# Sample attention of a decoder step: scan in rows, turned weights, a third set of page buffers

## The diff under test

The softplus, the sums over later positions and the exponential are done with (head, query) on the partitions and 512 positions along the row: VectorE scans the row backwards. Then the finished weights are turned (four transposes), the value products of the four pages are summed in PSUM, 32 rows for every four heads, and two transposes turn the output. The new tokens' share of the sum goes into a bias per request (bias_new). The page buffers get a third set, in the ring of weight panels (raw, and halves of w_hi and w_lo), so two panels of w_out_b (AHEAD_O) are loaded ahead in place of three; a third follows near the end. Request 1's keys are turned earlier. In layer 0 the sample rows v_out are made after the first tile and in four pieces between the tiles, and two panels are scaled earlier (EARLY).

```diff
+AHEAD_O = 2
+EARLY = 2
...
         at = [x1_base]
         vt = place("vt", [P, 2, T], F32, at)
+        at = [x1_base + size([P, KT, T]) - size([NS, E_A])]
+        lng_bc = place("lng_bc", [NS, E_A], F32, at)
         ws_nat = place("ws_nat", [P, NG, P], F32, at)
         params = place("params", [N_COL, P], F32, at)
-        lng_bc = place("lng_bc", [NS, E_A], F32, at)
+        at = [at_x1[0] - size([NS, E_A])]
         lnb_bc = place("lnb_bc", [NS, E_A], F32, at)
         assert at[0] <= at_x1[0]
 
@@ -261,8 +265,8 @@
         kp = place("kp", [P, KT, PAGES * P], F32, ats)
         kpage1 = place("kpage1", [P, PAGES, D], F32, ats)
         vpage1 = place("vpage1", [P, PAGES, D], F32, ats)
-        at_s = [max(at[0], ats[0] + size([NS, NH, NS]) + size([P, NP, QZ]) + size([P, NP, 2, NS]) +
-                    3 * size([NS, NH, NS]))]
+        at_s = [max(at[0], ats[0] + 4 * size([NS, NH, NS]) + size([P, NP, QZ]) + size([P, NP, 2, NS]) +
+                    size([P, PAGES, P]) + size([P, PAGES * DH]) + size([NS, NB, P]) + size([P, NB]))]
         at_s0 = at_s[0]
 
         kts = place("kts", [P, NP, NS], F32, at_s)
@@ -281,15 +285,29 @@
         xs_n = place("xs_n", [NS, NH, NS], F32, ats)
         as_n = place("as_n", [NS, NH, NS], F32, ats)
         ws_n = place("ws_n", [NS, NH, NS], F32, ats)
-        z_row = place("z_row", [P, PAGES * P], F32, new)
-        sp_b = place("sp_b", [P, PAGES, HQ], F32, new)
-        ws_b = place("ws_b", [P, PAGES, HQ], F32, new)
-        o_row = place("o_row", [P, D], F32, new)
-        assert new[0] <= ats[0] and PAGES * P == NH * NS
+        absz_b = place("absz_b", [P, PAGES * P], F32, new)
+        wr_b = place("wr_b", [P, PAGES * P], F32, new)
+        relz_b = place("relz_b", [P, PAGES * P], F32, new)
+        assert new[0] + size([NS, NH, NS]) == ats[0] and PAGES * P == NH * NS
+        wts_b = place("wts_b", [P, PAGES, P], F32, ats)
+        o_row = place("o_row", [P, PAGES * DH], F32, ats)
+        sp_rows = place("sp_rows", [NS, NB, P], F32, ats)
+        bias_new = place("bias_new", [P, NB], F32, ats)
         assert ats[0] <= at_s0
         at = [x1_base]
-        kpage = [place("kpage0", [P, PAGES, D], F32, at), kpage1]
-        vpage = [place("vpage0", [P, PAGES, D], F32, at), vpage1]
+        kpage0 = place("kpage0", [P, PAGES, D], F32, at)
+        vpage0 = place("vpage0", [P, PAGES, D], F32, at)
+        assert END_B % SLOTS == 0 and SLOTS == PAGES and KT * P == D
+        half = size([P, 2, KT, P])
+        kpage2 = place("kpage2", [P, PAGES, D], F32, [raw_at])
+        vpage2 = [place(f"vpage2{n}", [P, 2, D], F32, [raw_at + size([P, SLOTS, KT, P]) * (n + 1) + half])
+                  for n in range(2)]
+        kpage = [[t[:, g, :] for g in range(PAGES)] for t in (kpage0, kpage1, kpage2)]
+        vpage = [[t[:, g, :] for g in range(PAGES)] for t in (vpage0, vpage1)]
+        vpage.append([vpage2[g // 2][:, g % 2, :] for g in range(PAGES)])
+        SET = [0, 2, 1, 0, 2, 1, 0, 1]
+        TURN = [0, 0, 0, 1, 1, 1, 2, 2]
+        assert len(SET) == NB
...
+            def next_keys(b):
+
+                sp.wait_ge(keyed, (max(c for c in range(b) if SET[c] == SET[b]) + 1) * KEYS)
+                load_keys(b)
+
+            def next_values(b):
+
+                sp.wait_ge(v_full, max(c for c in range(b) if SET[c] == SET[b]) + 1)
+                load_values(b)
...
             sp.wait_ge(panel_done, END_B + SLOTS)
             load_keys(0)
             load_values(0)
+            sp.wait_ge(lo_made, END_B + AHEAD_O)
+            load_keys(1)
+            load_values(1)
             sp.wait_ge(turn_read, 2 * NP + 4)
             sp.dma_start(k_sample.rearrange("b q h d -> (b q) (h d)"), ks_nat[:, :]).then_inc(ks_out, 16)
             sp.dma_start(v_sample.rearrange("b q h d -> (b q) (h d)"), vs_nat[:, :]).then_inc(out_done, 16)
             sp.wait_ge(o_lo, NP)
             sp.wait_ge(kv_out[0], 16 * NP)
             sp.wait_ge(kv_out[1], 16 * NP)
-            load_keys(1)
-            load_values(1)
-            for b in range(2, NB + 1):
-                if b < NB:
-                    sp.wait_ge(keyed, (b - 1) * KEYS)
-                    load_keys(b)
-                if b > 2:
-                    sp.wait_ge(v_full, (b - 2) * 2)
-                    load_values(b - 1)
+            load_keys(2)
+            load_values(2)
+            next_keys(3)
+            next_keys(4)
+            next_values(3)
+            next_keys(5)
+            next_values(4)
+            next_keys(6)
+            next_values(5)
+            next_values(6)
+            next_keys(7)
+            load(w_out_b_v[:, :, AHEAD_O * P:(AHEAD_O + 1) * P])
+            next_values(7)
...
+            def sample_row(c):
+
+                cs = slice(c * (E_A // 4), (c + 1) * (E_A // 4))
+                if c == 0:
+                    pool.wait_ge(vout_step, 1)
+                pool.tensor_tensor(v_out[:, cs], v_out[:, cs], lng_bc[:, cs], ALU.mult).then_inc(vout_step, 1)
+                pool.wait_ge(vout_step, c + 2)
+                pool.tensor_tensor(v_out[:, cs], v_out[:, cs], lnb_bc[:, cs], ALU.add).then_inc(vout_done, 1)
...
+                        if peeled is not None:
+                            sample_row(peeled * 2 + k)
+
+                if hf == 0:
+                    turn(0)
+                    turn(1)
...
+                if layer == 0:
+                    for _ in range(EARLY):
+                        scale_next()
...
+                if first:
+                    nc.scalar.activation(v_out[:, :], v_nat[0:NS, QB, :], ACT.Identity, bias=ln_s[0:NS, 3, QB:QB + 1],
+                                         scale=ln_s[0:NS, 2, QB:QB + 1]).then_inc(vout_step, 1)
...
             def logs_b(b):
 
-                act.wait_ge(zs_full, b + 2)
-                nc.scalar.activation(sp_b[:, :, :].rearrange("p g n -> p (g n)"), zb[0][:, 0:PAGES * HQ], ACT.Abs)\
-                    .then_inc(act_step, 1)
-                logs_s(sp_b[:, :, :].rearrange("p g n -> p (g n)"))
+                act.wait_ge(zrow_full, b + 1)
+                nc.scalar.activation(absz_b[:, :], ob[0][:, :], ACT.Abs, bias=bias_row[:, 0:1]).then_inc(abs_done_s, 1)
+                act.wait_ge(abs_done_s, b + 1)
+                nc.scalar.activation(absz_b[:, :], absz_b[:, :], ACT.Exp, scale=-1.0).then_inc(act_step, 1)
+                ah.step()
+                act.wait_ge(act_step, ah.now())
+                nc.scalar.activation(absz_b[:, :], absz_b[:, :], ACT.Ln, bias=1.0).then_inc(logs_done, 1)
+
+            def weights_b(b):
+
+                act.wait_ge(left_s, b + 1)
+                if b == 0:
+                    act.wait_ge(biased, 1)
+                else:
+                    act.wait_ge(w_turned_s, b)
+                nc.scalar.activation(wr_b[:, :], relz_b[:, :], ACT.Exp, bias=bias_new[:, b:b + 1])\
+                    .then_inc(exps_done, 1)
+
+            def rows_b(b):
+
+                act.wait_ge(v_full, b + 1)
+                if b > 0:
+                    act.wait_ge(os_full, b + 1)
+                nc.scalar.activation(o_row[:, :], ob[1][:, 0:PAGES * DH], ACT.Copy).then_inc(v_read, 1)
 
             def step_s(b):
 
-                act.wait_ge(afters_done, b + 2)
-                nc.scalar.activation(ws_b[:, :, :].rearrange("p g n -> p (g n)"), zb[0][:, 0:PAGES * HQ], ACT.Exp)\
-                    .then_inc(exps_done, 1)
+                if b + 1 < NB:
+                    logs_b(b + 1)
                 if b + 2 < NB:
                     keys_out(b + 2, 0)
-                act.wait_ge(v_full, 2 * b + 1)
-                if b > 0:
-                    act.wait_ge(os_full, b + 1)
-                nc.scalar.activation(o_row[:, 0:512], zb[1][:, :], ACT.Copy).then_inc(v_read, 1)
+                rows_b(b)
                 if b + 1 < NB:
-                    logs_b(b + 1)
+                    weights_b(b + 1)
                 if b + 2 < NB:
                     keys_out(b + 2, 2)
...
-            def turn_logits(b):
-
-                pe.wait_ge(zrow_read, b + 1)
-                used = ident[:, :].rearrange("p (j c) -> p j c", c=QZ)[:, :, 0:NH]
+            def turn_weights_s(b):
+
+                pe.wait_ge(exps_done, b + 2)
                 for g in range(PAGES):
-                    mm = pe.matmul(zb[0][:, g * HQ:(g + 1) * HQ], z_row[:, g * P:(g + 1) * P], used,
-                                   start=g == 0, stop=False, skip_group_check=True)
-                mm.then_inc(zs_full, 1)
-
-            def after_s(b):
-
-                pe.wait_ge(softs_done, b + 2)
-                z = zb[0][:, 0:PAGES * HQ]
-                zv = z.rearrange("p (g n) -> p g n", g=PAGES)
-                sn = sp_n[:, :, b * NQ:(b + 1) * NQ]
+                    mm = pe.transpose(zb[0][:, g * P:(g + 1) * P], wr_b[:, g * P:(g + 1) * P], ident[:, :])
+                mm.then_inc(w_turned_s, 1)
+
+            def values_s(b):
+
+                pe.wait_ge(wts_done_s, b + 1)
```

(205 more changed lines are left out.)

53 lines of the change are left out of this document (27 added, 26 removed).

## The computation

```python
def stick_breaking(q, k, v, bias, q_pos, k_pos):
    ...
        z = jnp.einsum('bqhd,bkhd->bhqk', qi.astype(jnp.float32), k32) * scale + bias32
        mask = (k_pos[None, :] < pi[:, None])[None, None]
        log_1mb = jnp.where(mask, jax.nn.log_sigmoid(-z), 0.0)
        after = lax.cumsum(log_1mb, axis=3, reverse=True) - log_1mb
        w = jnp.where(mask, jnp.exp(jax.nn.log_sigmoid(z) + after), 0.0)
        return jnp.einsum('bhqk,bkhd->bqhd', w, v32)
...
past_k = cache_k[page_table].reshape(n_seq, n_pages * PAGE_SIZE, N_HEADS, HEAD_DIM)
past_v = cache_v[page_table].reshape(n_seq, n_pages * PAGE_SIZE, N_HEADS, HEAD_DIM)
```

## Baseline

| what | before |
| --- | --- |
| time, median of 3 (lowest to highest) | 1089.46 us (1089.18 to 1092.33) |
| the profiled execution, time / span | 1088.64 / 1086.9 us |
| TensorE busy, share of the span | 1033.2 us, 95% |
| VectorE / ScalarE / GpSimd busy | 593.6 / 431.5 / 230.4 us |
| mean granted TensorE clock | 0.961 |
| first request's sums to last request's outputs | 847 to 955 us |
| key copy out of PSUM, 128x1024: ScalarE / VectorE | 1.02 / 1.22 us |
| 128x512 elementwise step: ScalarE (PSUM, exp) / VectorE (PSUM) | 0.69, 0.71 / 0.75 us |
| TensorE's wait at the mixer's first tile, for ScalarE | 4.4 us |
| ScalarE step on v_out (32x2048) ahead of that tile | 2.09 us |

### Profiler output for the unedited kernel

One profiled execution on the slowest core, in us unless ns is written; L12 is line 12 of the kernel. 1 busy time (PEld: TensorE's weight loads), 2 busy tenths in 40 slices (PEclk: granted clock), 3 DMA queues, 4 the chain that ended last, 5 costly groups with the idle time before them and its releaser, 6 DMA issues.

```text
span 1086.9 us, 20219 instructions
## 1 busy us (share of the span) xinstructions
PE 1033.2 (95%) x7960; PEld 950.8 (87%) x7960; DVE 593.6 (55%) x821; ACT 431.5 (40%) x654; POOL 230.4 (21%) x196
## 2 busy tenths in 40 slices
PE   6999989999999999999999999999968999899996
PEld 6889979999999999999888888888846766689996
DVE  6544454444334446665658887788773333256634
ACT  5111144443123333332256657766672322223411
POOL 2000042221022222525522222230001000014231
PEclk8999989999999999999999999999976899889998
DMA  9322212223222233322122222322145777603202
GB/s 258 98 78 78 77 40 77 77 77 107 83 86 80 80 90 89 94 79 78 58 78 59 83 73 81 90 60 77 39 175 214 257 271 276 214 21 98 59 1 83
DMA packets 148268, 111.28 MB, mean 102 GB/s; under 512 B 3971, under 2 KB 138259, under 8 KB 148115
## 3 DMA queue, kind: packets, MB, share of 16 engines
q1 hardware_dynamic: 148210, 110.49, 33.0%
HBM read 103.53 MB, written 6.95 MB: 102 GB/s over the span
## 4 chain that ended last, share of the span: by engine, by line
PE 90%; DVE 5%; ACT 2%; issue 1%; DMA 1%; POOL 0%; DVEq 0%; SPq 0%; ACTq 0%; POOLq 0%
PE acc L1154 65%; PE acc L1457 2%; PE ob_pair L1381 2%; PE ob_pair L1310 2%; PE zb_pair L1515 2%; PE zb_pair L1279 1%; PE ob_pair L1471 1%; PE acc L1367 1%; PE acc L1356 1%; PE zb_pair L1356 1%; PE zb_pair L1506 1%; PE zb_pair L1367 1%; PE zb_pair L1480 1%; PE zb_pair L1491 1%; DVE vt L1713 1%
## 5 line engine op out<-in xcount | busy, mean ns | idle before, releaser
L1154 PE MATMUL acc<-act_hi,w_hi 128*128 128x272 f32 x1904 | 404.1, 294 | 8.6 <-DVE act_lo L1634 4.2
L1154 PE MATMUL acc<-act_hi,w_lo 128*128 128x272 f32 x1904 | 394.8, 289 | 0.0
L1154 PE MATMUL acc<-act_lo,w_hi 128*128 128x272 f32 x1904 | 394.5, 289 | 0.0
L1154 PEld LDWEIGHTS acc<-act_hi,w_hi 128*128 128x128 f32 x1904 | 299.7, 189 | 14.1 <-issue 9.1
L1154 PEld LDWEIGHTS acc<-act_lo,w_hi 128*128 128x128 f32 x1904 | 300.8, 189 | 0.0
L1154 PEld LDWEIGHTS acc<-act_hi,w_lo 128*128 128x128 f32 x1904 | 299.0, 190 | 0.0
L832 ACT ACTIVATE w_hi<-raw 128x1024 fp32r<-128x1024 f32 x120 | 125.2, 1048 | 149.0 <-PE acc L1154 144.0
L1605 DVE TENSOR_TENSOR w_lo<-raw,w_hi 128x1024 fp32r<-128x1024 f32 x120 | 155.9, 1300 | 15.7 <-ACT w_hi L832 14.3
L678 POOL TENSOR_TENSOR raw<-raw,cols 128x1024 f32<-128x1024 f32 x32 | 67.8, 2121 | 155.7 <-DMA raw<-in_w_kv_dram 83.1
L1883 DVE TENSOR_TENSOR_SCAN absz<-relz,absz 128x128 f32<-128x128 f32 (+3 forms) x64 | 65.2, 1060 | 1.6 <-ACT absz L999 1.6
L740 POOL TENSOR_TENSOR u_r<-u_r,s_t 128x544 f32<-128x544 f32 x16 | 36.2, 2266 | 134.6 <-DVE s_t L1808 134.6
(11 more groups left out here) (249 smaller groups left out, 1260.9 us busy)
## 6 DMA issues: line engine op xcount, KB each, us to landing
raw<-in_w_in_a_dram SPq DMA_DIRECT2D x48, 512.0 KB, 4.1
kpage<-in_cache_k_dram SPq DMA_DIRECT2D x32, 512.0 KB, 5.9
vpage<-in_cache_v_dram SPq DMA_DIRECT2D x32, 512.0 KB, 5.4
raw<-in_w_out_a_dram SPq DMA_DIRECT2D x16, 512.0 KB, 3.9
raw<-in_w_ple_gate_dram SPq DMA_DIRECT2D x16, 512.0 KB, 3.8
raw<-in_w_kv_dram SPq DMA_DIRECT2D x16, 512.0 KB, 3.8
raw<-in_w_in_b_dram SPq DMA_DIRECT2D x16, 512.0 KB, 3.9
raw<-in_w_out_b_dram SPq DMA_DIRECT2D x8, 512.0 KB, 5.4
```

Source lines behind the costliest of these rows:

```text
L1154: mm = pe.matmul(t[:, c, 0:TH], wt[:, s, kt, :], xt[:, kt, c * TH:(c + 1) * TH], start=start and kt == kts[0] and wt is w_hi and xt is xh, ...
```

## Forecast, written ahead of the run

Both changed places were taken as bound by TensorE. With 34 us saved in the requests and 1 to 2 at the mixer, 1089.5 - 35.5, plus 2 us for late pages, gave 1056 us, range 1045 to 1073.

## On the chip

The edit saved 5.0% of the run time.

The changed kernel took 1032.33 us (median of 4, 1031.43 to 1042.54) beside 1089.32 us of the kernel before: a ratio of 0.9501, 95% interval 0.9433 to 0.9569. The profiled execution took 1031.56 us, its span is 1029.8 us, 57.1 us shorter than before. TensorE is busy for 977.2 us (56 us less), VectorE for 608.8, ScalarE for 428.7, GpSimd for 234.6; the mean granted TensorE clock is 0.982.

The account below looks back on a forecast made before the run.

Parts of the forecast that it names:

- Eight requests in 73.5 us in place of 108: Sample attention: 10 us for each of six requests with keys, 7.5 and 6 for the last two; 34 us saved.
- Laying out the new tokens' sums costs about what earlier key turns give back: New tokens' sums against key turns done earlier: the added and returned work about cancel.
- The mixer's start, 1 to 2 us: TensorE's 4.4 us wait for the normalised tile, behind a 2.09 us ScalarE step that moves away: 1 to 2 us gained.
- The early scaling: Early scaling, together with one fewer early w_out_b panel: worth about nothing.
- Loads limited to the 308 GB/s of an even request: Page loads: 33.5 MB for eight requests takes 109 us, from near 790 to 900 to 905, just ahead of the need.
- The 2 us kept back for late pages: Page loads: 2 us added to the forecast time for pages that come late.
- Slower through gaps of 2 us in each request, 1105 us: Requests: gaps halve the clock for the whole stretch, 8.8 us become near 16, total 1105 us; slower given chance 0.03.

## Review

### Why the prediction was wrong

The main cause of the measured outcome is the one forecast: TensorE's work on each sample request fell. The running sums, the turn of the logits and the eight-slice turn of the outputs are gone, a request takes 8.94 us in place of 13.55, and the eight take 70.4 us in place of 107.7: 37.4 of the 57.1 us. With about 3.9 us of unused matmuls put back into each request it took 12.09 us and the kernel 1056.2. TensorE's busy time a request fell from 12.98 to 8.41 us, which is 4.57 of the 4.60 us gained. The third page set alone, with the old computation, gave nothing measurable (ratio 1.0007, interval 0.9987 to 1.0026); taken away from the new computation it cost about 13 us: 6.9 ahead of the first request, where the second request's keys then come late, 5.2 in the eight requests, which now need pages at over 400 GB/s, and 1.4 behind them. The second cause is TensorE's clock: where waits ahead of the requests and at the mixer's start were filled with work, the half clock that had followed them went too.

Point by point:

- Eight requests in 73.5 us in place of 108, a saving of 34 us, with 10 us for each of six that have keys to turn and 7.5 and 6 for the last two: right in mechanism, 3.4 us too small, and closer in sum than in its parts. The six took 54.2 us, not 60: the key copies were priced as standing in the loop's way, and TensorE waited for them only 0.53 us a request. The last two took 16.2 us, not 13.5: without keys TensorE waits there for ScalarE and VectorE, which also split a panel of w_out_b there (about 1.5 us, an estimate), and its clock falls to half (the last values took 3.68 in place of 1.91 us). That the two errors partly cancel is luck.
- "Laying out the new tokens' sums costs about what earlier key turns give back": this step failed, and by the most. The stretch from the prompt's last dense products to the first request's own pass got 8.7 us shorter. Before, TensorE idled through chains of ScalarE and VectorE steps ahead of the requests and then worked at half clock: from 836 to 847 us the granted clock was 0.55, the new tokens' values took 3.67 us and 32 key turns 5.82. After, the key turns fill those gaps, the clock stays at 1.00, and the values take 1.92 us. The kernel before, busy time by stretch (length, PE, PEld, DVE, ACT, POOL busy, PEclk, DMA share, GB/s) and two pieces of its chain of waits:

```profile
836.00:847.00 11.00, 10.95 (x54) 10.66 (x55) 2.49 (x4) 2.79 (x5) 0.00 (x0) 0.55 0.77 308
```

```profile
836.05 3.67 PE ob_pair L1557 x16
...
841.62 5.82 PE acc L1457 x32
```

With request 1's keys moved back behind the gaps the kernel took 1039.7 us, 7.4 more (6.7 between the profiled spans). Request 1's logits then came 5.8 us later: 3.1 us through the clock and 2.6 us through TensorE standing idle. The prediction counted the work that moves, and neither the idle time that it fills nor the clock that idle time takes from the work behind it. Not all of the 8.7 us belongs to the moved turns. About 2 us of it stand just ahead, where the kernel before ran the last output products of the prompt (1.98 against 1.11 us) and the first 16 key turns (3.04 against 1.90) at half clock. Two of the seven kernels profiled did so, the kernel before and the one with unused matmuls put back, and the second has the new code there; so this part seems to vary from one execution to the next. The Trainium skill, "TensorE: Matmul & The Clock Gate", Part 1, "What's actually happening", says that the throttled state is the default one and that activity lifts it. The trace agrees, with 0.74 behind the emptier stretch and 1.00 behind the fuller one.
- The mixer's start, 1 to 2 us, from moving the 2.09 us ScalarE step on v_out out of the way of the normalised tile: it was 6.0. The 4.4 us wait went altogether, since two products now run in it, and with it the half clock behind it (2.07 + 0.56 us against 0.89 + 0.33). That the order of the products changed too stands in the full diff of the change, and the prediction did not count it. With the part in layer 0 undone the kernel took 1041.98 us, 9.7 more, of which 7.1 us lie up to the end of layer 0.
- The early scaling "worth about nothing": where layer 0 ends, TensorE now gets its first panel of the next stage without half-clock matmuls (48 of them took 7.54 us before, 54 take 6.77), and the stretch is 1.6 us shorter. That the part in layer 0 with the scaling does this is shown by undoing both together (1.5 us); neither was tried alone.
- Loads limited to the 308 GB/s of an even request: wrong. That was what the old loop asked for, not what the queue can give; the new loop drew 404 to 414 GB/s over the 27 us from 831 to 858 us. The conclusion, that pages come just ahead of the need and that the third set is what makes it so, held for all that: TensorE waited for keys 1.0 us with three sets and 8.9 with two, 3.7 of them ahead of the first request. The 2 us kept back for late pages were about 1 too many.
- The 3.5 us after the requests were not forecast. They are clock as well: the first product of w_out_b took 6.28 in place of 8.26 us, the first turn of the final rows 1.97 in place of 3.62. The first product took 8.18 and 8.26 us in the two profiled kernels with the old computation and 6.26 to 7.69 us in the five with the new one, so 1.4 of its 2.0 us can come and go without the change. The turn was 1.97 in three of the kernels profiled and 3.45 to 3.62 in the other four, in no order that the change explains, so this part may not belong to the change.
- Slower through gaps of 2 us in each request, 1105 us: it did not come. The gaps were 0.5 us, and the granted clock stayed at 1.00 from 831 to 888 us.

The terms missed add up: 3.4 in the requests, 8.7 ahead of them, 4.5 at the mixer, 1.6 where layer 0 ends, 3.5 at the end, and 2 us of reserve are the 23.7 us between 1056 and 1032.3. Over half of it, 14.8 us, stands in three places where TensorE had waited several microseconds, ahead of the requests, at the mixer's start and where layer 0 ends. None of the three was priced with the whole wait and the slower clock behind it.

### What to carry to other kernels

Price an idle stretch of TensorE with the clock behind it: look for matmuls of one kind that take twice their usual time after a gap, and count filling the gap as both gains. The second gain is not certain: of four waits for keys in the kernel with two page sets, those of 3.7 and 2.1 us were followed by half clock and those of 1.8 and 1.2 us were not, and the same stretch can run at either clock in two executions. Take the bandwidth of a loop as what it asked for until its DMA share stands near 1; here a deeper buffer was worth nothing measurable to the loop that asked for less than it got (1086.19 against 1086.49 us), and about 13 us once the loop itself was faster. To learn what paces a loop over several engines, put unused work back on one of them and see how much comes out as time: here 3.15 of 3.92 us.

### What the runs showed of the hardware

In the changed kernel page loads ran at 404 to 414 GB/s over three stretches of 9 us each at a DMA share of 1.02 to 1.04, from HBM into SBUF, 512 KB a transfer. The Trainium skill, "DMA: Bandwidth & Descriptors", "Where 436 GB/s comes from", puts the fabric's ceiling at 435 GB/s and says that for transfers between HBM and SBUF the HBM side, about 358 GB/s, binds. Here one core drew more than that, and the measurement decides. The same page of the Trainium skill, section "Measured", gives about 358 GB/s as each core's share when both cores of an HBM domain stream; no run here had a second core at work.

A value product cut into 16 matmuls of 128x256 with 32 columns of weights, summed over pages in PSUM, takes 1.86 to 1.91 us at full clock, no more than the eight of 128x512 before (1.00 + 1.07 us): twice the weight loads cost nothing that shows here.
